# A streaming encoder block on eight cores: both pairs' mixing stages first, and the output projection in seven products

**Profiler page.** How to read it: one execution, slowest core, us unless ns; L and a number is a source line. 1 busy time by engine, 2 the same in 40 slices (tenths; PEclk the granted TensorE clock), 3 DMA queues, 4 the chain that set the end, 5 groups by cost and what they waited for, 6 DMA issues and landing times.

```text
span 2421.3 us, 31725 instructions; the slowest of 8 cores (2418.2 to 2421.3 us)
## 1 busy us (share of the span) xinstructions
PE 2363.6 (98%) x11371; PEld 1083.3 (45%) x11371; DVE 1294.7 (53%) x1922; ACT 679.3 (28%) x1250; POOL 147.4 (6%) x254
## 2 busy tenths in 40 slices
PE   6999999999999999999999999999999999999996
PEld 2444444444444444444444444444444444444445
DVE  5666547465455547333667772655545454552236
ACT  2233444133333221111223334432222222201133
POOL 0000000000000000000110000000000000000002
PEclk9999999999999999999999999999999999999998
DMA  9898668679898544867598736847444444456656
GB/s 213 136 133 114 225 216 186 114 136 151 135 145 143 101 85 92 169 142 230 153 167 138 122 100 230 216 115 132 87 87 88 87 87 87 79 109 138 190 198 140
DMA packets 74939, 339.92 MB, mean 140 GB/s; under 512 B 7968, under 2 KB 14368, under 8 KB 52256
## 3 DMA queue, kind: packets, MB, share of 16 engines
q0 software_dynamic: 35680, 240.14, 55.0%
q1 hardware_dynamic: 39104, 97.75, 12.5%
HBM read 466.31 MB, written 65.54 MB: 220 GB/s over the span
## 4 chain that ended last, share of the span: by engine, by line
PE 93%; DVE 4%; issue 2%; DMA 1%; ACT 1%; DVEq 0%; SPq 0%; ACTq 0%; POOLq 0%
PE bank L74 93%; DVE XG L80 1%; DVE F L80 1%; DVE unit L80 1%; DVE XG L86 1%; DMA unit<-wst_in 1%; DMA F<-xt 0%; ACT tt L77 0%; ACT F L77 0%; DVE F L86 0%; SPq L92 0%; DVE tt L80 0%; ACT L77 0%; DVEq L71 0%; DVE bank L80 0%
## 5 line engine op out<-in xcount | busy, mean ns | idle before, releaser
L74 PE MATMUL bank<-XG,unit 128*128 128x512 bf16 x8032 | 1767.0, 380 | 15.8 <-DVE XG L80 6.4
L74 PEld LDWEIGHTS bank<-XG,unit 128*128 128x128 bf16 x8032 | 785.1, 98 | 969.9 <-issue 32.2
L77 ACT ACTIVATE tt<-bank 128x512 f32<-128x512 f32 (+2 forms) x594 | 353.4, 597 | 1099.4 <-PE bank L74 944.8
L74 PE MATMUL bank<-F,unit 128*128 128x512 bf16 (+1 forms) x2640 | 559.2, 369 | 1.7 <-ACT F L77 1.3
L74 PEld LDWEIGHTS bank<-F,unit 128*128 128x128 bf16 x2640 | 258.0, 98 | 287.1 <-issue 4.0
L80 DVE TENSOR_TENSOR unit<-unit 128x1024 bf16<-128x1024 bf16 (+1 forms) x480 | 303.6, 669 | 54.0 <-PE bank L74 38.0
L80 DVE TENSOR_TENSOR bank<-bank,tt 128x512 f32<-128x512 f32 x152 | 106.4, 700 | 340.7 <-PE bank L74 340.7
L80 DVE TENSOR_TENSOR tt<-bank,tt 128x512 f32<-128x512 f32 x134 | 92.5, 691 | 190.8 <-PE bank L74 190.8
L80 DVE TENSOR_TENSOR F<-bank,tt 128x512 bf16<-128x512 f32 (+1 forms) x144 | 99.4, 691 | 116.5 <-PE bank L74 97.8
L77 ACT ACTIVATE tt<-F 128x512 bf16<-128x512 f32 (+2 forms) x155 | 92.3, 607 | 234.3 <-DVE F L80 194.7
L80 DVE TENSOR_TENSOR tt<-tt 128x512 f32<-128x512 f32 (+1 forms) x142 | 97.9, 690 | 103.5 <-ACT tt L77 97.7
(11 more groups left out here) (57 smaller groups left out, 575.3 us busy)
## 6 DMA issues: line engine op xcount, KB each, us to landing
unit<-wst_gu POOLq DMA_DIRECT2D x92, 1024.0 KB, 10.0
unit<-wst_in POOLq DMA_DIRECT2D x32, 1024.0 KB, 16.9
unit<-wo_bf POOLq DMA_DIRECT2D x32, 1024.0 KB, 9.2
unit<-wst_dp POOLq DMA_DIRECT2D x32, 896.0 KB, 10.6
unit<-wq_bf POOLq DMA_DIRECT2D x16, 1024.0 KB, 12.8
F<-xt SPq DMA_DIRECT2D x55, 256.0 KB, 6.4
F<-xt SPq DMA_DIRECT2D x27, 512.0 KB, 10.9
yT<-XG SPq DMA_DIRECT2D x22, 512.0 KB, 4.2
```

What stands on the lines that cost most here:

```text
L74: return self.engine.matmul(out, **kw) if self.engine is not None else Nothing()
L77: return self.engine.activation(**kw) if self.engine is not None else Nothing()
```

**Old kernel.**

| What | Value |
|---|---|
| time, median of three runs | 2423.42 us |
| profiled execution, its own time | 2422.85 us |
| its span on the slowest core | 2421.3 us (cores 2418.2 to 2421.3) |
| TensorE matmul busy | 2363.6 us (98%), 11371 instructions |
| TensorE weight load busy | 1083.3 us (45%) |
| VectorE busy | 1294.7 us (53%) |
| ScalarE busy | 679.3 us (28%) |
| DMA moved | 339.92 MB, mean 140 GB/s |
| mean granted TensorE clock, every core | 0.995 |
| chain that ended last | TensorE 93%, VectorE 4%, issue 2%, DMA 1%, ScalarE 1% |

**Task.**

```python
h    = rms_norm(x, g0)                                   # D_MODEL = 2048
B, C, u, v = split(h @ w_in, 4)                          # w_in 2048 x 4096
y_a  = rms_norm_per_head(B * causal_conv3(C * u))        # 8 heads of 128
y_b  = rms_norm_per_group(group_linear(mean_w(v) - v)) * pool_scale   # w = 2, 4, 8, 16
m    = concat(y_a, y_b) @ w_out                          # 2048 x 2048
x    = x + rms_norm(m, g1)
hf   = rms_norm(x, g2)
ff   = (silu(hf @ w_gate) * (hf @ w_up)) @ w_down        # D_FF = 5632
x    = x + rms_norm(ff, g3)
```

**Patch.** The order of the stages becomes: in and out of pair 0, in and out of pair 1, gate/up and down of pair 0, gate/up and down of pair 1. The output projection has eight units per pair; the first two stay plain and six run in seven products, with four operand sums per pair and four weight sums per unit on VectorE. Its weights come by casting DMAs straight from w_out, once per pair, and the bf16 copy in DRAM is gone. The mixing result is scaled by g1, stored to a new DRAM tensor `mod`, and later read back with x, normalized and added (`chain`): pair 0 during the input projection of pair 1, pair 1 during gate/up of pair 0. The next operand is made beside the output projection (`side`): from x for pair 1's input projection, from the stored x1 for pair 0's gate/up. Pair 0 has no plain gate/up group left, and pair 1 has one of the 22. Statistics over channels are now summed by TensorE from pairs of squares that VectorE adds.

```diff
...
-STD_P = 3
+STD_F = 14
...
+GROUPS = [[(f, kind) for f in order for kind in ("g", "u")]
+          for order in (list(range(22)), list(range(STD_F + 1, 20)) + list(range(STD_F)) + [20, 21])]
...
+N_PLAIN = 2
+OUT_PLAIN = [(par, i) for par in range(2) for i in range(2 * N_PLAIN)]
...
+SIDE = {n: list(range(5 * n - 10, 5 * n - 5)) for n in range(2, 6)}
+SIDE[6], SIDE[7] = list(range(20, 26)), list(range(26, 32))
+NX_AT = {2 + n: n for n in range(KC)}
+MIX_AT = {1 + n: n for n in range(KC)}
+CHAIN_AT = {2 + n: n for n in range(KC)}
...
-        for h in range(2):
-            stages += [("out", p, h, i) for i in range(8)]
-        stages += [("std", p, 0, f, z) for f in range(STD_P) for z in range(2)]
-        stages += [("std", p, 1, 0, z) for z in range(2)]
-        for n in range(NG):
-            stages.append(("gu", p, n))
+        stages += [("out", p, u) for u in range(8)]
+    for p in range(2):
+        if p == 1:
+            stages += [("std", p, STD_F, z) for z in range(2)]
+        stages += [("gu", p, n) for n in range(NG[p])]
         for c in range(N_SEVEN):
...
-    wo_bf = nc.dram_tensor("wo_bf", [8, 128, 4096], BF16, kind="Internal").ap()
...
+    mod = nc.dram_tensor("mod", [NTILE, 128, KC, TT], F32, kind="Internal").ap()
...
+            def out_stat(p, u):
+                for par in range(2):
+                    b = bank("ost", p, par, keep=True) if u == 0 else ps("ost", p, par)
+                    q.wait_ge(dv.sem, dv.at("out_add", p, par, u))
+                    ones_mm(b[:], out_sq(u, par)[:, 0:TT], u == 0, u == 7).then_inc(mm.sem, mm.tick(("ost", p, par, u)))
+                    if u == 7:
+                        bank_ring.give("ost", p, par)
+
...
+                for u in range(N_PLAIN, 8):
+                    st, z = ("out", p, u), u % 2
+                    a = bank("oa", p, u)
+                    unit_ready(st)
+                    product(a, quad(st, 0), xgk(32), True, ("oP1", p, u))
+                    b = bank("ob", p, u)
+                    q.wait_ge(dv.sem, dv.at("oS1", p, u))
+                    q.wait_ge(dv.sem, dv.at("oT", p))
+                    product(b, SQ(z, 0), held8(OT1), True, ("oP5", p, u))
+                    if u > N_PLAIN:
+                        out_p4(p, u - 1)
+                    q.wait_ge(ac.sem, ac.at("os1", p, u))
+                    q.wait_ge(dv.sem, dv.at("oS2", p, u))
+                    product(a, SQ(z, 1), held8(OT2), False, ("oP6", p, u))
+                    if u == N_PLAIN:
+                        out_stat(p, 0)
+                    c = bank("oc", p, u)
+                    product(c, quad(st, 1), xgk(40), True, ("oP2", p, u))
+                    q.wait_ge(ac.sem, ac.at("os5", p, u))
+                    q.wait_ge(dv.sem, dv.at("oS4", p, u))
+                    product(b, quad(st, 0), lambda k: F0[:, k, :], False, ("oP3", p, u))
+                    q.wait_ge(ac.sem, ac.at("oh2", p, u))
+                    q.wait_ge(dv.sem, dv.at("oS3", p, u))
+                    product(a, quad(st, 2), held8(OT3), False, ("oP7", p, u))
+                    out_stat(p, u - 1)
 
...
             first_norm(0)
             for p in range(2):
                 in_stage(p)
-                out_tile(p, 0)
-                out_tile(p, 1)
-                std_tile(p, 0)
-                std_tile(p, 1)
+                out_stage(p)
+            for p in range(2):
+                if p == 1:
+                    std_tile(p, 0)
+                    std_tile(p, 1)
                 gu_fast(p)
                 dn_seven(p)
                 dn_rest(p)
...
+            def mixed_evac(p, par, i, src, *released):
+
+                u, e = divmod(i, 2)
+                if u >= 2:
+                    q.wait_ge(mm.sem, mm.at("ost", p, par, u - 2))
+                elif u == 1:
+                    q.wait_ge(mm.sem, mm.at("pst", p, 15, 1))
+                else:
+                    q.wait_ge(dv.sem, dv.at("y", p, 15))
+                act(AF.Square, out_sq(u, par)[:, e * TT:(e + 1) * TT], src, ("out_sq", p, par, i))
+                out = mo_take(p, par, i)
+                q.activation(out=out, in_=src, func=AF.Identity, scale=cst(C_G1 + i)).then_inc(
+                    ac.sem, ac.tick(("mo", p, par, i), *released))
+
...
+            def chain_x1(p, n):
+                par, m = divmod(n, 8)
+                km, kx = 2 * n % 4, (2 * n + 1) % 4
+                mo, x = chain_buf(p, km), chain_buf(p, kx)
                 q.wait_ge(ac.sem, ac.at("rs1", p, par))
-                q.wait_ge(ac.sem, ac.at("e", "out", p, par, 0))
-                chain_scale(p, par, 0)
-
...
+                q.wait_ge(chain_in[km].sem, chain_in[km].at("cm", p, n))
+                tt(two(mo), two(mo), rs1v(p, par).unsqueeze(1).to_broadcast([128, 2, TT]), ALU.mult, ("ms", p, n))
+                q.wait_ge(chain_in[kx].sem, chain_in[kx].at("cx", p, n))
+                q.wait_ge(dv.sem, dv.at("ms", p, n))
+                tt(x, mo, x, ALU.add, ("x1", p, par, m))
+
+            def chain_add(p, n):
+                q.wait_ge(ac.sem, ac.at("chain_sq", p, n))
+                sq = chain_sq(p, n)
+                tt(sq[:, 0:TT], sq[:, 0:TT], sq[:, TT:2 * TT], ALU.add, ("chain_add", p, n))
...
+            def side(p, x):
+
+                (t, k), i = divmod(x, KC), x % 6
+                q.wait_ge(side_in[i].sem, side_in[i].at("side", p, x))
+                if p == 0:
+                    q.wait_ge(ac.sem, ac.at("x_rs2", t))
+                    q.wait_ge(mm.sem, mm.at("in_done", 0, 1))
+                    stt(xg(t, k), side_buf(x), cst(C_G0 + k), Tt[2 + t][:], ALU.mult, ("side", p, x), ("xg", 1, t, k))
+                else:
+                    q.wait_ge(ac.sem, ac.at("rs2", 0, t))
+                    q.wait_ge(mm.sem, mm.at("in_done", 1, 1))
+                    stt(xg(t, k), side_buf(x), cst(C_G2 + k), rs2v(0, t), ALU.mult, ("side", p, x), ("xf", 0, t, k))
+
...
+                tt(OT1, XB(48), XB(32), ALU.subtract)
...
+                tt(OT2, F0[:, 0:8, :], OT1, ALU.subtract)
+                tt(OT3, F0[:, 0:8, :], XB(48), ALU.subtract)
+                own()
+                tt(OT4, XB(40), OT2, ALU.subtract, ("oT", p))
+                sums_a(N_PLAIN)
...
-                    src = wo_bf[st[3]]
-                    q.wait_ge(CONV_OF("wo", st[3]).sem, CONV_OF("wo", st[3]).at("wo", st[3]))
+                    src = w_out_d[st[2]]
...
+            for p in range(2):
+                if p == 1:
+                    for n in range(8):
+                        add_y(0, 1, n)
+                    done(*[("std", p, STD_F, z) for z in range(2)])
...
+            def load_chain(p, n):
+                par, m = divmod(n, 8)
+                km, kx = 2 * n % 4, (2 * n + 1) % 4
+                if n >= 2:
+                    q.wait_ge(dv.sem, dv.at("x1", p, *divmod(n - 2, 8)))
+                for i in (2 * m, 2 * m + 1):
+                    c = mo_out[mo_buf(OUT_POS[(par, i)])]
+                    q.wait_ge(c.sem, c.at("mo", p, par, i))
+                c = chain_in[km]
+                q.dma_start(out=two(chain_buf(p, km)), in_=mod[2 * p + par][:, 2 * m:2 * m + 2, :]).then_inc(c.sem, c.landed(("cm", p, n)))
+                if n >= 2:
+                    t, k = divmod(n - 2, 8)
+                    q.wait_ge(x1_out[t][k].sem, x1_out[t][k].at("x1", p, t, k))
+                    q.wait_ge(ac.sem, ac.at("chain_sq", p, n - 2))
+                c = chain_in[kx]
+                q.dma_start(out=two(chain_buf(p, kx)), in_=xt[2 * p + par][:, 2 * m:2 * m + 2, :]).then_inc(c.sem, c.landed(("cx", p, n)))
...
+                    src = yT[t]
+                q.dma_start(out=side_buf(x), in_=src[:, k, :]).then_inc(c.sem, c.landed(("side", p, x)))
...
+            def store_mo(p, n):
+                par, i = OUT_SEQ[n]
+                q.wait_ge(ac.sem, ac.at("mo", p, par, i))
+                c = mo_out[mo_buf(n)]
+                q.dma_start(out=mod[2 * p + par][:, i, :], in_=mov(mo_buf(n))).then_inc(c.sem, c.landed(("mo", p, par, i)))
...
+            for n in range(KC):
+                load_square(n)
+            out_stage(0)
+            chain(0)
+            out_stage(1)
+            chain(1)
...
```

More of the change, by code:

```diff
@@ L122, in restart @@
         self.turn, self.holder, self.kept = 0, {}, set()
[L125 to L149, removed]
 J0 = 2
@@ L182 @@
 HALF = TT // 2
[L185 to L191, removed]
+HALVES = [(STD_F, e2) for e2 in range(2)]
 def unit_stages():
@@ L225, in unit_stages @@
         turn.append(s)
-    return stages, slot, before, before_sums, before_isums
-STAGES, SLOT, BEFORE, BEFORE_SUMS, BEFORE_ISUMS = unit_stages()
+    return stages, slot, before, before_sums, before_chain[0]
+STAGES, SLOT, BEFORE, BEFORE_SUMS, BEFORE_MIX = unit_stages()
 PLACE = {st: n for n, st in enumerate(STAGES)}
@@ L307, in gt, with ot @@
             return Tt[gt_ring.of.get(key, 0)]
+        def ot(*key):
+            return Tt[ot_ring.of.get(key, 0)]
         def cst(c):
@@ L583, in stats @@
```

(166 more changed lines are left out.)

766 lines of the change are left out of this document (376 added, 390 removed).

**Predicted.** TensorE was taken to bound the kernel: 2423.4 us less 35.7 us for 166 fewer matmuls, plus 4 us for seams and starving, gives about 2392 us, with 2382 to 2409 us in eight of ten cases.

**Outcome.** The edit cost 5.1% of the run time.

The kernel became slower. The median rose from 2423.54 us (four runs) to 2547.61 us (four runs), ratio 1.0508 with a 95% interval of 1.0487 to 1.0528. The lowest time after is 2545.34 us. The chips on which the experiments ran disturbed many executions, of the kernel before too, so for each experiment the lowest time stands beside its ratio, together with the median span of the eight cores in its profiled execution (2537.6 us for the kernel after).

A forecast was written before the change was run, and what follows sets the result against it.

The forecast's parts named there:

- The matmuls removed: Output projection and gate/up: 96 and 80 matmuls fewer, statistics about 10 more, so 166 fewer, worth 35.7 us at 0.215 us each.
- What is added is DMA, and 4 us cover seams and starving: Across the changed stages: the addition is DMA, mostly hidden by units fetched ahead; 4 us allowed for seams and starving.
- the ten more statistic matmuls: Statistics on TensorE: 80 matmuls where 70 were, growth that hardly shows beside the 169 of before.
- The rival named: Gate/up beside pair 1's chain: 14.3 us of DMA per 12.1 us unit, late chain loads; about 2435 us, slower chance 0.06.
- The price of one DRAM-to-DRAM conversion: In the rival's DMA sum: about 11 us each, from the first window's 0.94 share less its other loads.
- DMA bytes of the output stages: In an output unit: weights, stores and operands need 13.0 us of DMA beside 12.1 us of products, by estimate.

**Why the prediction was wrong.**

The time was forecast at 2392 us with a range of 2382 to 2409 us, and came out at 2545 to 2548. Each step in turn:

**The matmuls removed: right.** 166 fewer were counted from the code and 166 fewer are in the trace (weight loads 11371 to 11205). At 0.215 us each they are worth 35.7 us, and they were saved. The steady part of pair 1 still runs with TensorE busy for 733.3 us of 740.

**"What is added is DMA, and 4 us cover seams and starving": this step failed, in kind and in size.** It priced the added work only in bytes and allowed 4 us, while the waits of TensorE rose by 113 us (39.7 to 152.7 us on one core), and some 39 us more fit the slower clock behind them. VectorE was busy for only 53% of the span and ScalarE for 28%, and the forecast took their time as free. But the added pieces stand in their programs between the operations on which TensorE depends. The Trainium skill, "PSUM — Partial Sum Buffer", section "Engine vs sequencer instructions", calls the queues of ScalarE and VectorE strictly first in, first out. By that rule a wait of a side piece is a wait of everything behind it. The trace agrees: in the second output stage VectorE waited 13.4 us for a side load, the sums that TensorE needed stood behind it, and TensorE waited 11.2 us. In gate/up of pair 0 VectorE waited 78.4 us in 13 waits for x loads, and TensorE idled 42 us there.

**The main cause of the slowdown** is thus side work in the in-order programs of VectorE and ScalarE, beside stages in which TensorE has little slack. The runs split the 122 us between before and after:

- Waits of VectorE for the loads of the side and chain pieces are the largest part. With the same loads and the same work, but with operands that need no load, the kernel's lowest time fell from 2545.3 to 2495.5 us. With the waits kept and the loads cut to 16 of 512 columns it fell to 2497.9 us, so it is the bytes of these loads that count. The chain turns through two pairs of buffers, the one of x held until its store has landed: SyncE, which issues the loads, waited 145.3 us for such landings in 295 us. One x load took 18 us where a unit lasts 12 us. The DMA engines were at a share of 0.75 to 0.85 in these stretches; that this share makes the loads long is likely and not shown.
- The added squares, sums and scaling in the two input stages cost 41 us: with these operations on 16 columns the kernel took 2504.6 us. The largest piece is in the second input stage, 218.1 to 198.1 us on one core.
- A PSUM bank kept for each added statistic cost 4 to 14 us. Without kept banks the kernel took 2525.9 us, 19 us less (28 us by the median span of the cores), but that run also left out 70 statistic matmuls worth 15.1 us. In the first input stage the bank is the largest part: that stage fell from 218.4 to 204.9 us on one core, 2.4 us of it matmuls, where cutting the work gave 4 us. The forecast counted the ten more statistic matmuls and overlooked the bank that they hold.
- The eight accumulating stores, which the change put in one burst at the start of pair 1, delayed a weight unit by 14 us and TensorE by 10 us. With their bytes cut, and with the waits and the added work also gone, the span from there on was 9 us shorter. They were not run alone.

With waits, work and stores left out together the kernel took 2452.6 us, 93 us less, so these three are separate in the main and overlap by some 7 us. With the kept banks left out as well it took 2448.8 us, with a new wait of 31 us of TensorE on one core that this version made itself. The one core without that wait took 2415.5 us, or some 2431 us with the 70 matmuls that it lacks. The 39 us from there to the forecast, with the turns from input to output stage among them, were not traced to one cause.

**The rival named: the mechanism half right, its likelihood misjudged.** Full DMA engines with VectorE waiting in order on late chain loads was named as the way to a slower kernel, at 2435 us and with a chance of 0.06 for any slower kernel. Those waits are the largest part. But the time was 110 us above even that, since the rival left out the side pieces' own work, the kept bank, the burst, and the slow clock behind each wait. It also counted bytes against the length of a unit. In fact the DMA share stayed below 1 there (0.83), and the loads were late within the time from a buffer's release to its next use. The price of one DRAM-to-DRAM conversion in it, 11 us, came from a window's total and was not checked by a run.

**DMA bytes of the output stages: the estimate of a nearly full share was fair, its consequence was not.** 13.0 us of transfers for 12.1 us of products was forecast. The shares measured are 0.75 and 0.85 over 115 and 112 us, in which TensorE did some 7.5 and 7 units (421 and 398 weight loads, 56 in a unit). By estimate from these that is some 12 and 13 us of transfers for a unit. No weight unit was late there. The side loads were, and TensorE waited up to 11.2 us behind them in one piece.

**What to carry to other kernels.**

A low busy share of VectorE does not make work on it free. Before a piece is put into an in-order program, ask which operation that TensorE needs stands behind it, from which moment its load can be issued (the buffer must be released, also by its store), and how long such a load takes at the DMA share of that stage. Price a long-lived accumulator as one PSUM bank less in the ring, not as its few matmuls. And count some of the matmuls behind every new wait at the lower clock. A matmul that only makes a statistic can also be the place where TensorE waits, so its operand is as urgent as that of a large product.

**What the runs showed of the hardware beyond what was expected.**

- Many short waits cost about a third as much again in clock: on one core 113 us more of waits came with some 39 us that neither they nor the number of matmuls explain, while the mean granted clock fell from 0.995 to 0.975.
- A 512 KB load took 18 us in the chain's stretch, where the median of that group over the whole span is 7.1 us. The share there was 0.83, below 1. By the 12.5% of the span that 97.75 MB of this queue took before the change, such a load asks for some 1.6 us of all 16 engines, by estimate.
- One PSUM bank of eight, held through a stage, cost some 11 us in a stretch of 218.4 us: without it the stretch took 204.9 us, 2.4 us of the difference being 11 matmuls fewer.
